# Second passes of a two-layer decoder trunk: the first product of the MLP also by seven half-size products

**Profile.** How to read it: one execution, slowest core, us unless ns; L and a number is a source line. 1 busy time by engine, 2 the same in 40 slices (tenths; PEclk the granted TensorE clock), 3 DMA queues, 4 the chain that set the end, 5 groups by cost and what they waited for, 6 DMA issues and landing times.

```text
span 2693.5 us, 49496 instructions; the slowest of 8 cores (2680.6 to 2693.5 us)
## 1 busy us (share of the span) xinstructions
PE 2587.8 (96%) x16619; PEld 1556.8 (58%) x16860; DVE 1838.6 (68%) x3259; ACT 1348.6 (50%) x2155; POOL 868.0 (32%) x956
## 2 busy tenths in 40 slices
PE   3999999999999999999999999998999999999998
PEld 1444444545656666676676444444666766666675
DVE  3577777777656667776767777767666657666766
ACT  4787777783545443223225756644454443334333
POOL 4556555442434421000003344424334430121111
PEclk9999999999999999999999999999999999999999
DMA  9854444457453349856626666652443346222411
GB/s 191 153 133 108 111 110 110 110 106 161 108 154 100 95 149 184 190 127 162 147 81 164 166 161 185 152 165 79 123 144 95 116 145 147 95 79 86 149 65 63
DMA packets 126410, 348.12 MB, mean 129 GB/s; under 512 B 13904, under 2 KB 16464, under 8 KB 115280
## 3 DMA queue, kind: packets, MB, share of 16 engines
q1 hardware_dynamic: 107008, 266.29, 32.1%
q0 software_dynamic: 19152, 78.65, 18.1%
HBM read 301.90 MB, written 117.44 MB: 156 GB/s over the span
## 4 chain that ended last, share of the span: by engine, by line
PE 86%; DMA 4%; issue 3%; ACT 3%; DVE 2%; POOL 2%; DVEq 0%; ACTq 0%; SPq 0%; POOLq 0%
PE ps L743 42%; PE ps L1171 29%; PE ps L1394 4%; PE ps L1340 4%; PE ps L1011 3%; PE ps L984 2%; DMA sb_arena<-w_in 1%; DMA xs<-sb_arena 1%; DMA sb_arena<-xs 1%; DMA sb_arena<-x 1%; ACT L412 1%; POOL sb_arena L1387 1%; PE ps L1377 0%; PE ps L888 0%; DVE sb_arena L1139 0%
## 5 line engine op out<-in xcount | busy, mean ns | idle before, releaser
L743 PE MATMUL ps<-sb_arena 128*128 128x512 bf16 x5962 | 1351.3, 380 | 15.3 <-DMA sb_arena<-w_in 5.4
L743 PEld LDWEIGHTS ps<-sb_arena 128*128 128x128 bf16 x6144 | 596.5, 98 | 693.9 <-issue 11.5
L1171 PE MATMUL ps<-sb_arena 128*128 128x256 bf16 x7168 | 801.4, 273 | 11.5 <-DVE sb_arena L1139 10.7
L1171 PEld LDWEIGHTS ps<-sb_arena 128*128 128x128 bf16 x7168 | 703.1, 98 | 111.5 <-issue 12.1
L692 POOL TENSOR_TENSOR sb_arena<-sb_arena 128x512 f32<-128x512 f32 (+1 forms) x259 | 362.5, 1400 | 933.8 <-ACT sb_arena L689 905.7
L1183 DVE SCALAR_TENSOR_TENSOR sb_arena<-ps,sb_arena 128x256 f32<-128x256 f32 x1280 | 526.5, 477 | 189.5 <-PE ps L1171 185.1
L1133 ACT ACTIVATE sb_arena<-ps 128x512 f32<-128x512 f32 x512 | 304.1, 595 | 654.3 <-PE ps L743 596.9
L1139 DVE TENSOR_TENSOR sb_arena<-sb_arena 128x512 bf16<-128x512 f32 x288 | 224.4, 780 | 314.7 <-ACT sb_arena L1133 314.4
L1152 DVE TENSOR_TENSOR sb_arena<-sb_arena 128x1024 bf16<-128x1024 bf16 x320 | 259.2, 846 | 45.1 <-ACT sb_arena L1136 36.7
L689 ACT ACTIVATE sb_arena<-sb_arena 128x512 f32<-128x512 f32 x273 | 168.0, 622 | 66.4 <-POOL sb_arena L692 32.1
L412 ACT ACT_TABLE_LOAD x124 | 159.1, 1283 | 41.1 <-PE ps L743 29.6
(11 more groups left out here) (129 smaller groups left out, 1898.3 us busy)
## 6 DMA issues: line engine op xcount, KB each, us to landing
xs<-sb_arena SPq DMA_DIRECT2D x320, 256.0 KB, 5.0
sb_arena<-xs SPq DMA_DIRECT2D x160, 512.0 KB, 6.4
sb_arena<-w_ff POOLq DMA_DIRECT2D x32, 1024.0 KB, 11.3
sb_arena<-ada_w POOLq DMA_DIRECT2D x72, 256.0 KB, 5.5
sb_arena<-x SPq DMA_DIRECT2D x64, 256.0 KB, 4.6
hs<-sb_arena SPq DMA_DIRECT2D x16, 1024.0 KB, 12.3
sb_arena<-hs SPq DMA_DIRECT2D x16, 1024.0 KB, 8.7
sb_arena<-xs SPq DMA_DIRECT2D x64, 256.0 KB, 4.7
```

The source lines that it names most:

```text
L743: parts = [(lambda e, kc=kc: e.matmul(bk(B), w[:, kc, col0:col0 + 128], hT[:, kc, :], start=kc == 0, stop=kc == 7), [wb, hb[kc]], c_mm(512 ...
L1171: parts.append((lambda e, m=m, fc=fc, h=h, r=r: e.matmul(bk(Bm)[:, h * H:(h + 1) * H], w[:, fc, m * 128:(m + 1) * 128], r, start=h == 0 an ...
```

**Timings so far.**

- Time, median of 5 runs: 2692.22 us (2691.92 to 2743.26)
- Profiled execution: time, span: 2695.02 us, 2693.5 us
- PE busy: 2587.8 us, 96%
- DVE busy: 1838.6 us, 68%
- ACT busy: 1348.6 us, 50%
- POOL busy: 868.0 us, 32%
- Chain that ended last: PE 86%, DMA 4%, issue 3%, ACT 3%, DVE 2%, POOL 2%
- Its largest lines: PE L743 (512 columns) 42%, PE L1171 (256 columns) 29%
- Granted clock of the cores: 0.992 to 0.995

**Task.**

```python
D_MODEL, BATCH, SEQ, DEPTH, D_FF = 1024, 8, 4096, 2, 4096
...
for layer in range(DEPTH):
    sh1, sc1, g1, sh2, sc2, g2 = ada_modulation(c, ada_w[layer], ada_b[layer])
    h = rmsnorm(x, norm_mix_g[layer]) * (1.0 + sc1) + sh1
    ...
    x = x + g1 * y      # y: conv and recurrence in layer 0, spatial gating in layer 1
    h = rmsnorm(x, norm_ffn_g[layer]) * (1.0 + sc2) + sh2
    hid = jnp.square(jax.nn.relu(jnp.einsum('bsd,df->bsf', h, w_ff1[layer])))
    x = x + g2 * jnp.einsum('bsf,fd->bsd', hid, w_ff2[layer])
return rmsnorm(x, final_g)
```

**Change tried.** In the second passes both products of the MLP now go by seven half-size products. `ff1_halves` takes the place of `ff1` there: per tile 224 matmuls with 256 columns. For it VectorE and GpSimd make weight sums once a pass (`first_sums`) and VectorE makes five sums of blocks of the input a tile (in `prepare`); partial sums go through small f32 buffers. `ff2` is written anew for the second passes: products that share an output accumulate in one PSUM bank, and only then are added into the residual; the first passes keep the old form as `ff2_plain`. The input tile of a second pass has one buffer in place of two. The modulation vectors of layer 1 are made 2 a tile in the first pass of layer 0 and 5 a tile in the second. Layer 1's spatial weights are made in the norm's buffers, and several weight slots are dealt out anew.

```diff
...
-        TP = 52.5
+        TP = (52.5, 49.0)
 
         FFS = {(0, 0): ((5, 4, 3, 6), (1, 2, 0, 9), (10, 11, 7)),
-               (0, 1): ((12, 13, 14, 15), (5, 4, 3, 6), (1, 2, 0)),
-               (1, 0): ((0, 1, 2, 4), (5, 6, 7, 9), (10, 11, 12)),
-               (1, 1): ((13, 14, 15, 3), (0, 1, 2, 4), (5, 6, 7))}
+               (0, 1): ((12, 13, 14, 15), (10, 11, 7, 9), (1, 2, 0), (5, 4, 3), 6),
+               (1, 0): ((0, 1, 2, 7), (9, 6, 12, 13), (14, 15, 10)),
+               (1, 1): ((3, 4, 5, 11), (14, 15, 10, 13), (9, 6, 12), (0, 1, 2), 7)}
+        FUSED = (0, 3)
+        FADD = 4
+        POOLED1 = ((7, 0), (6, 0), (7, 1), (6, 1))
+        POOLED2 = (7, 6)
...
+        def half_buffers(l, o):
+            lo = slot_lo[FFS[l, 1][4]]
+            reg = Region([(lo, lo + SLOT)])
+            o["Th"] = {i: tile(reg, "Th%d" % i, [128, 4, H], BF16) for i in (1, 6, 7)}
+            o["part"] = [tile(r, "part%d" % i, [128, 2, H], F32, nbuf=2)
+                         for i, r in enumerate((reg, Region([(A_NRM + 2048, A_NRM + 4096)]),
+                                                Region([(8 * SLOT + 4096, 8 * SLOT + 6144)])))]
+            o["z"] = tile(Region([(8 * SLOT, 8 * SLOT + 4096)]), "z", [128, 2, TT], F32, nbuf=2)
+            o["hT"] = [tile(Region([(A_HT, A_HT + 8192)]), "hTh", [128, 8, TT], BF16, nbuf=16)] * 2
...
+                    eng = "pool" if p and i in POOLED2 else "dve"
+                    G.add(eng, lambda e, d=d, x=x, y=y, op=op, hs=hs: e.tensor_tensor(
                         out=d[0][:, hs, :], in0=A[x][0][:, hs, :], in1=A[y][0][:, hs, :], op=op),
-                        [A[x][1], A[y][1]], [d[1]], key + 0.1 * n, 1.25)
+                          [A[x][1], A[y][1]], [d[1]], key + (8.0 if p else 0.1) * n, 1.25 if eng == "dve" else 4.7)
...
+        def first_sums(l, w1, key):
+
+            homes = FFS[l, 1][3]
...
+                for n, (i, x, y, op) in enumerate(((2, "21", "22", ALU.add), (5, "11", "12", ALU.add),
+                                                   (1, "11", "22", ALU.add), (7, "12", "22", ALU.subtract),
+                                                   (6, "21", "11", ALU.subtract))):
+                    d = out[i][g] if i in (2, 5, 1) else q[x, g]
+                    eng = "pool" if (i, g) in POOLED1 else "dve"
+                    G.add(eng, lambda e, d=d, x=q[x, g], y=q[y, g], op=op: e.tensor_tensor(
+                        out=d[0], in0=x[0], in1=y[0], op=op),
+                          [q[x, g][1], q[y, g][1]], [d[1]], key + 12.0 * g + 0.1 * n, 1.25 if eng == "dve" else 4.7)
...
+                    Th = o["Th"]
+                    for n, (dst, x, y, op) in enumerate(((Th[1], (0, 0), (1, 1), ALU.add), (Th[6], (0, 0), (0, 1), ALU.add),
+                                                         (Th[7], (1, 0), (1, 1), ALU.add),
+                                                         (None, (0, 1), (1, 1), ALU.subtract),
+                                                         (None, (1, 0), (0, 0), ALU.subtract))):
+                        xa, xbufs = hq(ti, *x)
+                        ya, ybufs = hq(ti, *y)
+                        da, dbufs = (dst[0], [dst[1]]) if dst else (xa, xbufs)
+                        dve(lambda e, xa=xa, ya=ya, da=da, op=op: e.tensor_tensor(out=da, in0=xa, in1=ya, op=op),
+                            xbufs + ybufs, dbufs, key + 30 + 0.1 * n, 0.6)
...
-                    if n in (1, 3, 5, 7, 9, 11, 13):
+                    if n % 2 or n % 4 == 2:
...
+            def ff1_halves(ti, b):
+                flat = hid.rearrange("p a c t -> p (a c) t")
+                Th, F = o["Th"], w1
+                grow, mid, grow_ops = [None] * 8, [None] * 4, [[], [], [], []]
+
+                def product(B, col, i, m, start=False):
+                    w, wb = F[i][m // 4]
+                    parts = []
+                    if i not in Th:
+                        kh, nh = {2: (0, 0), 5: (1, 1), 3: (0, 1), 4: (1, 0)}[i]
+                        r, rb = hq(ti, kh, nh)
+                    else:
+                        r, rb = Th[i][0], [Th[i][1]] * 4
+                    for kc in range(4):
+                        parts.append((lambda e, kc=kc, r=r, w=w: e.matmul(
+                            bk(B)[:, col:col + H], w[:, kc, (m % 4) * 128:(m % 4) * 128 + 128], r[:, kc, :],
+                            start=start and kc == 0, stop=kc == 3, skip_group_check=True), [wb, rb[kc]], c_mm(H)))
+                    return parts
+
+                def part(m):
+                    v, pb = o["part"][(m // 2) % 3]
+                    return v[:, m % 2, :], pb[m % 2]
+
+                def first(m, k):
+                    B = grow[m] = bank("ff")
+                    op = pe(product(B, 0, 2, m, True) + product(B, H, 5, m), [B], k, barrier[-4:])
+                    grow_ops[m // 2].append(op)
+                    t, tb = part(m)
+                    act(lambda e: e.activation(out=t, in_=bk(B)[:, 0:H], func=AF.Copy), [B], [tb], k - 20, c_act(H, True))
+                    dve(lambda e: e.tensor_tensor(out=t, in0=bk(B)[:, H:TT], in1=t, op=ALU.add), [B, tb], [tb], k - 20,
+                        0.34)
+                    return op
+
+                def square(src, b_src, f0, step, k):
+                    out, ob = flat[:, f0:f0 + step + 1:step, :], [hidb[f0], hidb[f0 + step]]
+                    act(lambda e: e.activation(out=out, in_=src.rearrange("p (a b) -> p a b", b=H), func=AF.Square),
+                        b_src, ob, k, c_act(TT))
+
+                def second(m, k):
+                    B, q = grow[m], m % 2
+                    pe(product(B, 0, 4, m) + product(B, H, 3, m), [B], k)
+                    act(lambda e: e.activation(out=rt[:, q, :], in_=bk(B), func=AF.Relu), [B], rtb[2 * q:2 * q + 2],
+                        k - 20, c_act(TT, True))
+                    square(rt[:, q, :], rtb[2 * q:2 * q + 2], m + 8, 8, k)
+
+                def shared(i, k):
+                    B = mid[i] = bank("ff")
+                    pe(product(B, 0, 1, 2 * i, True) + product(B, H, 1, 2 * i + 1), [B], k, grow_ops[i])
+                    for h in range(2):
+                        t, tb = part(2 * i + h)
+                        dve(lambda e, h=h, t=t: e.tensor_tensor(out=t, in0=bk(B)[:, h * H:(h + 1) * H], in1=t,
+                                                                op=ALU.subtract), [B, tb], [tb], k - 20, 0.34)
+
+                def third(m, k):
+                    B = grow[m]
+                    pe(product(B, 0, 7, m) + product(B, H, 6, m), [B], k)
+                    t, tb = part(m)
+                    z, zb = o["z"][0][:, m % 2, :], o["z"][1][m % 2]
+                    zz = z.rearrange("p (a b) -> p a b", b=H)
+                    dve(lambda e: e.tensor_tensor(out=zz, in0=bk(B).rearrange("p (a b) -> p a b", b=H),
+                                                  in1=t.unsqueeze(1).to_broadcast([128, 2, H]), op=ALU.add),
+                        [B, tb], [zb], k - 20, 0.62)
+                    if m in FUSED:
+                        dve(lambda e: e.scalar_tensor_tensor(out=flat[:, m:m + 25:24, :], in0=zz, scalar=0.0, in1=zz,
+                                                             op0=ALU.max, op1=ALU.mult), [zb],
+                            [hidb[m], hidb[m + 24]], k - 4, 0.75)
+                        return
+                    act(lambda e: e.activation(out=z, in_=z, func=AF.Relu), [zb], [zb], k - 4, c_act(TT))
+                    square(z, [zb], m, 24, k - 4)
+
+                def both(f, i, k):
+                    return [f(2 * i + h, k + 0.87 * h) for h in range(2)][0]
+
+                begun[ti] = both(first, 0, b)
+                for i in range(4):
+                    k = b + 1.73 + 6.05 * i
+                    both(second, i, k)
+                    shared(i, k + 1.73)
+                    if i < 3:
+                        both(first, i + 1, k + 2.6)
+                    both(third, i, k + 4.33)
+                    if i % 2:
+                        hidden_sums(i // 2, k + 4.33)
...
+                def first(m, k):
+                    B = grow[m] = bank("f2")
+                    two, five = product(B, 0, 2, m, True), product(B, H, 5, m)
+                    pe(two[:6] + five[:6], [B], k)
+                    pe(two[6:] + five[6:], [B], k + 5.2)
+                    act(lambda e: e.activation(out=part(m), in_=bk(B)[:, 0:H], func=AF.Copy), [B], [rtb[m]], k,
+                        c_act(H, True))
+                    dve(lambda e: e.tensor_tensor(out=part(m), in0=bk(B)[:, H:TT], in1=part(m), op=ALU.add),
+                        [B, rtb[m]], [rtb[m]], k - 6, 0.34)
+
+                def part(m):
+                    return rt[:, m // 2, (m % 2) * H:(m % 2 + 1) * H]
+
+                def shared_product(q, k):
+                    B = bank("f2")
+                    barrier.append(pe(product(B, 0, 1, 2 * q, True) + product(B, H, 1, 2 * q + 1), [B], k))
+                    for h in range(2):
```

(86 more changed lines are left out.)

206 lines of the change are left out of this document (130 added, 76 removed).

**Outcome.** New time over old: 1.0145, so slower.

The changed kernel is slower. Its time over that of the kernel before is 1.0145, with a 95% interval of 1.0122 to 1.0167; the profiled execution took 2729.8 us against 2695.0 before, with spans of 2708.7 to 2728.0 us. Disturbed executions, which both kernels have, are left out of the ratio.

What follows compares the result with a forecast made beforehand. The prediction took TensorE to bound the changed stages, so time there is matmul count times cost. From 2692 us it took 42 for the tiles and added 6 for the entries, 2656; it predicted 2655 us, range 2638 to 2684.

Steps and rivals of the forecast that it cites:

- TensorE bounds the second passes: Second passes, two tiles: TensorE busy 104.5 of 105 us at full clock, VectorE 78 us in layer 0, 71 in layer 1.
- a tile falls with the price of its matmuls: Second passes: time is the count of matmuls times their cost; a tile falls from 52.5 to 49.9 us.
- the saving: First product of second passes: 27.6 us a tile becomes the second product's 25.0; 2.6 us less, 42 us over 16 tiles.
- VectorE would be busy for some 43 of 50 us in a steady tile: Second-pass tile: after work lost and gained, VectorE is close to full but under TensorE; a few short waits, no new limit.
- The way to the slower side: Second passes: VectorE falls behind with partial sums, PSUM banks free late; tile 54 us, kernel about 2716; slower by over 0.2%: 0.08.
- I put 6 us to these entries: Entries of second passes and layer 1's mixer: weights load into slots freed later, GpSimd's weight sums come late; 6 us.
- GpSimd's sums as late for the first tile: Entry of second passes: weight sums on GpSimd come late for the first tile; part of the 6 us for entries.
- its account of VectorE's work: Per tile: loses adds 7.6 us, squares 6.4, layer 0 modulation vectors 4.4; gains at most 11.4, 7.5 and 3.7 us.

**Why the prediction was wrong.**

The prediction was 2655 us, with a range of 2638 to 2684, so faster; the kernel became slower by 1.45%, some 2730 us.

That TensorE bounds the second passes and that a tile falls with the price of its matmuls was right, and the saving a little too small. It was put at 2.6 us a tile, 42 in all, with 25.0 us for 224 matmuls read from a busy time, in which the end of a group overlaps the next group's start. Measured, a tile fell from 52.1 to 49.2 us in layer 0 and from 52.3 to 49.5 in layer 1, some 45 us over 16 tiles: 192 matmuls of 256 columns are busy for 21.12 us, but the next group starts after 20.96, which is 109.2 ns each and 24.5 us for 224. The Trainium skill, "VectorE: DVE Perf Modes", section "The TRN2 errata — SBUF-src ops pay a fixed extra latency per instruction", gives a matmul 6 cycles more than its columns at 2.4 GHz, an estimate of 109.2 ns; the trace agrees.

That VectorE would be busy for some 43 of 50 us in a steady tile, and not be the limit, was right: 88.2 of 105 us in layer 0 and 83.3 in layer 1, 42 and 40 of 50. The way to the slower side that it named, tiles of 54 us throughout, did not come about.

The step that failed is "I put 6 us to these entries", the price put on the entries of the second passes and of layer 1's mixer. The stage changes lost 79 us of mean span over the cores, against the 45 gained. The main cause is the weight sums, made anew for the first product and as before for the second, at the entry of each second pass, while TensorE waits for what VectorE makes there for the tiles. About 54 of the 79 us go with them, in two parts.

The first part, 28 us, is GpSimd's share of the sums, which held VectorE up: an addition of one element per partition took 4.10 us beside one of GpSimd's sums, 0.15 alone, and eight such holds made some 29 us of VectorE's time at one entry. With all weight sums on VectorE the ratio to the kernel before fell from 1.0145 to 1.0023 and the mean span by 28 us, though VectorE had ten microseconds more work at each entry. Neither TensorE nor VectorE waited for a result of GpSimd at the entry of layer 0's second pass, and TensorE waited 0.5 us there for a weight sum, so it is not that the sums came late. When GpSimd made the sums once more for nobody, the ratio rose to 1.0192; but there some of VectorE's own sums had to follow the spare ones, so that rise is not the hold alone.

The second part, 26 us, is the sums on VectorE itself, at a moment when TensorE waits for it. With all of them on VectorE and two further edits, told below, the mean span was 2681 us, and leaving the weight sums out took off another 26. Ten of the twenty sums of an entry are the second product's, which the kernel before made on VectorE as well, without a wait of TensorE at that entry; beside the new work they may no longer be free. How much of the 26 is VectorE's time and how much the products' wait for a sum is not shown apart. By the ratios to the kernel before, the two parts are 33 and 20 us.

The prediction counted GpSimd's sums as late for the first tile, not as something that stops VectorE, and its account of VectorE's work had only the steady tile and not the entry.

The rest is of the same kind as far as it is known. A row loaded while the mixer's weights filled the DMA queues held VectorE up for 7.9 us at the end of layer 0's second pass; loading it 100 us earlier let the mixer begin 7 us sooner. Making all modulation vectors in the second pass again let it begin 9 us sooner, with no harm to the tiles. With these two edits and all sums on VectorE the kernel was slightly faster than before (ratio 0.9965), but the input of the mixer's first tile still came late behind the weights, and ScalarE, in order, kept the last ReLUs back for 7.9 us. Holding the weights until the input had landed removed this wait and let the mixer begin 13 us sooner, but the mixer then took 9 us longer, and the ratio to the kernel before stayed at 0.9965. What makes layer 1's mixer 13 us longer in the changed kernel than before was not settled; with all sums on VectorE and the two edits, 6 of the 13 were left.

**What to carry to other kernels.**

Price a change at its stage changes and not only in its steady tile: work made once a stage, transfers that lost their early slot, and engines that run in order meet there, and here they took more than the tiles gave. Work moved to an engine that seems idle is only free if the two engines don't hold each other up; the same sum was cheaper on the busy engine (1.2 us) than on the idle one (2.7 to 4.0 us of hold each). When the tile begins to need a further engine for its partial sums, look for everything that engine may stand behind, a late row as much as a long instruction.

**What the runs showed of the hardware.**

A VectorE addition with a PSUM operand ran at full speed beside GpSimd's sum (two in 0.76 us), while one of a single element with both operands in SBUF took 4.10 us.

A wait of TensorE cost more than its length. In the ten microseconds that held the wait of 4.96 us at the entry of layer 0's second pass the granted clock was 0.66, so part of that stretch ran at the lower of the two levels, 1.2 GHz. The 40 matmuls behind the wait stood in 6.49 us, 162 ns each, where 109 ns is the price in a steady tile: 2.1 us more.
